# One matmul for both row parts in half of the first 64 keys, and 112 candidates in the second selection round

**Trace summary.** The page is one execution under the profiler, slowest core; times in us unless marked ns, Lnnn a source line. Parts: engine busy times, 40 slices in busy tenths (PEclk is TensorE's granted clock), DMA queues, the critical chain, the costliest instruction groups (busy, mean ns, idle before and its releaser), DMA issues.

```text
span 2135.7 us, 48900 instructions
## 1 busy us (share of the span) xinstructions
PE 2120.8 (99%) x14774; PEld 1842.3 (86%) x14774; DVE 1236.0 (58%) x2433; ACT 1188.8 (56%) x2287; POOL 1713.0 (80%) x1316
## 2 busy tenths in 40 slices
PE   9999999999999999999999999999999999999999
PEld 7878899999888888888878788999988888888887
DVE  5756448966666555423357564598665666554333
ACT  5555665555555545556555556655555555545565
POOL 7766678988788888888897576799888788888887
PEclk9999999999999999999999999999999999999999
DMA  7433445555545554555574344455555545555555
GB/s 288 158 127 129 148 148 174 181 177 177 166 158 167 168 173 163 194 196 188 190 257 149 119 137 139 149 183 181 180 166 167 166 166 167 168 174 195 191 186 177
DMA packets 101502, 367.87 MB, mean 172 GB/s; under 512 B 11568, under 2 KB 12848, under 8 KB 101168
## 3 DMA queue, kind: packets, MB, share of 16 engines
q1 hardware_dynamic: 97344, 354.46, 49.6%
q10 hardware_dynamic: 4080, 12.42, 1.6%
HBM read 365.78 MB, written 1.05 MB: 172 GB/s over the span
## 4 chain that ended last, share of the span: by engine, by line
PE 96%; DVE 1%; ACT 1%; issue 1%; POOL 1%; ACTq 0%; DVEq 0%; POOLq 0%
PE acc L1211 11%; PE acc L1297 11%; PE acc L1299 11%; PE acc L1298 11%; PE acc L1201 6%; PE acc L1202 6%; PE acc L1203 6%; PE acc L967 6%; PE acc L969 5%; PE acc L968 5%; PE acc L1210 5%; PE aux L1255 4%; PE aux L900 2%; PE aux L1078 1%; PE aux L1111 1%; PE acc L927 1%
## 5 line engine op out<-in xcount | busy, mean ns | idle before, releaser
L490 POOL TENSOR_TENSOR w_lo<-raw,w_hi 128x512 fp32r<-128x512 f32 x1312 | 1712.8, 1317 | 412.9 <-ACT w_hi L524 313.9
L524 ACT ACTIVATE w_hi<-raw 128x512 fp32r<-128x512 f32 x1348 | 843.7, 629 | 653.0 <-PE acc L969 177.8
L1297 PE MATMUL acc<-w_hi,eg 128*128 128x512 f32 x1024 | 402.6, 393 | 0.0
L1299 PE MATMUL acc<-w_hi,eg 128*128 128x512 f32 x1024 | 399.0, 390 | 0.0
L1298 PE MATMUL acc<-w_lo,eg 128*128 128x512 f32 x1024 | 398.5, 389 | 0.0
L1925 DVE TENSOR_TENSOR eg<-big,eg 128x256 fp32r<-128x256 f32 x256 | 166.8, 652 | 390.4 <-ACT eg L781 388.6
L1211 PE MATMUL acc<-h_rows,w_hi 128*128 128x512 f32 x1024 | 355.8, 397 | 0.0
L1201 PE MATMUL acc<-h_rows,w_hi 128*128 128x256 f32 x1024 | 290.4, 284 | 0.0
L1202 PE MATMUL acc<-h_rows,w_hi 128*128 128x256 f32 x1024 | 289.8, 283 | 0.0
L1203 PE MATMUL acc<-h_rows,w_lo 128*128 128x256 f32 x1024 | 289.8, 283 | 0.0
L1210 PE MATMUL acc<-h_rows,w_lo 128*128 128x256 f32 x896 | 249.7, 279 | 0.0
(11 more groups left out here) (270 smaller groups left out, 2978.1 us busy)
## 6 DMA issues: line engine op xcount, KB each, us to landing
raw<-stream_dram SPq DMA_DIRECT2D x674, 512.0 KB, 3.3
big<-parb_dram ACTq DMA_DIRECT2D x2, 2128.0 KB, 10.3
big<-mem_dram ACTq DMA_DIRECT2D x2, 1024.0 KB, 5.2
big<-pm_dram ACTq DMA_DIRECT2D x2, 768.0 KB, 15.9
X<-x_dram ACTq DMA_DIRECT2D x1, 1024.0 KB, 8.4
out_dram<-X SPq DMA_DIRECT2D x2, 512.0 KB, 2.9
big<-parr_dram ACTq DMA_DIRECT2D x2, 448.0 KB, 11.9
big<-mem_dram ACTq DMA_DIRECT2D x1, 512.0 KB, 4.9
```

The source lines that it names most:

```text
L490: nc.gpsimd.tensor_tensor(w_lo[:, k % SLOTS, :], raw[:, k // PER_CHUNK, k % PER_CHUNK, :], w_hi[:, k % SLOTS, :].bitcast(F32), ALU.subtrac ...
L524: nc.scalar.activation(w_hi[:, k % SLOTS, :], raw[:, (k // PER_CHUNK) % RAW, k % PER_CHUNK, :], ACT.Copy).then_inc(hi_ready, 1)
L1297: pe_.matmul(dst, eg[:, q % 2, 0, ts], w_hi[:, slot, :], start=start, stop=False)
L1299: ins = pe_.matmul(dst, eg[:, q % 2, 1, ts], w_hi[:, slot, :], start=False, stop=stop)
```

**Starting point.**

| what | before |
|---|---|
| time, median of 3 (lowest to highest) | 2136.8 us (2136.13 to 2137.11) |
| profiled execution: span | 2135.7 us |
| PE busy | 2120.8 us, 99% of the span |
| PE weight loads busy | 1842.3 us, 86% |
| POOL busy | 1713.0 us, 80% |
| DVE busy | 1236.0 us, 58% |
| ACT busy | 1188.8 us, 56% |
| chain of waits that ended last | PE 96%, DVE 1%, ACT 1%, issue 1%, POOL 1% |
| L490, POOL, w_lo, 128x512 | x1312, mean 1317 ns |
| L524, ACT, w_hi, 128x512 | x1348, mean 629 ns |
| L1916, DVE, sum of a key's two halves | x128, mean 692 ns |

**Task.**

```python
q = (ht @ wq).reshape(T, 8, 2, 64)
s1 = einsum('thd,kd->thk', q[:, :, 0], keys1)      # 128 keys
s2 = einsum('thd,kd->thk', q[:, :, 1], keys2)      # 128 keys
v1, i1 = top_k(s1, 16)
v2, i2 = top_k(s2, 16)
cand = (v1[..., :, None] + v2[..., None, :]).reshape(T, 8, 256)
cv, ci = top_k(cand, 16)
a = take_along_axis(i1, ci // 16, axis=-1)
b = take_along_axis(i2, ci % 16, axis=-1)
e = a * 128 + b
g = softmax(cv, axis=-1)
act = gelu(einsum('thkd,td->thk', u_tab[e], ht))
return einsum('thk,thkd->td', g * act, v_tab[e])
```

**Modification.** Keys with key modulo 4 equal to 0 or 2 below 64 now use `key_both` and `key_sum` (32 of 64 in each layer; the last 64 keys do so as before). VectorE's sums of these keys are put between its selection steps by a count of weights (`keys_between`), with the sums of keys 60 and 62 inside the loop that packs the slot parts. ScalarE makes two high parts ahead of a key's gelu instead of behind it. The second selection round has 4 x 16 + 12 x 4 = 112 candidates: the first four rows whole and four columns of the other twelve; the row and column of a candidate are worked out from its place. One `settle` (a semaphore increment) in the first round is gone.

```diff
@@ -110,6 +110,21 @@
 G_TOK = 8
 G_STEPS = S // G_TOK
 HALF = KEYS // 2
+SUMMED = (0, 2)
+FIRST_SUMS = HALF // 4 * len(SUMMED)
+SUMS = FIRST_SUMS + KEYS - HALF
+SPACING = 47
+NARROW = 4 * 16 + 12 * 4
+def in_halves(key):
+    return key >= HALF or key % 4 in SUMMED
+def sums_before(key):
+    return sum(in_halves(k) for k in range(key))
 LOAD_AT, MEM_AT = HALF + 4, (HALF + 20, HALF + 28, HALF + 36, HALF + 44)
 PARTS = 3
@@ -334,7 +352,7 @@
             xq_rows=1, xq_square=2, xq_sums=2,
             xq_sqrt=1, xs_ready=XH, xp_exp=XH,
             cv_ready=1, w_exp=1, w_ready=1,
-            u_sum=KEYS - HALF, u_out=KEYS, hot_a_made=2 * G_STEPS, hot_b_made=2 * G_STEPS, hot_w_made=2 * G_STEPS, g_full=2 * G_STEPS, g_out=2 * G_STEPS,
+            u_sum=SUMS, u_out=KEYS, hot_a_made=2 * G_STEPS, hot_b_made=2 * G_STEPS, hot_w_made=2 * G_STEPS, g_full=2 * G_STEPS, g_out=2 * G_STEPS,
             eg_hi=KEYS, eg_ready=KEYS,
             acc_free0=sum(v == 0 for v in PARITY.values()), acc_free1=sum(v == 1 for v in PARITY.values()))
         PRIMED = dict(layer_free=2, half_free=1, u_out=4, g_out=2, acc_free0=1, acc_free1=1)
@@ -766,12 +784,13 @@
                 def key_out(i, key):
-                    if key < HALF:
+                    if in_halves(key):
+                        per_body = 4 if key >= HALF else len(SUMMED)
+                        act.wait_ge(sig["u_sum"].sem, layer * SUMS + i * per_body + sums_before(key + 1))
+                        rows = key_rows(i, key)
+                    else:
                         act.wait_ge(used, layer * PIECES + i * 8 + (PROJ + SLOTS + 2 * (key + 1)))
                         rows = acc[:, key % 4, 0:S]
-                    else:
-                        act.wait_ge(sig["u_sum"].sem, layer * (KEYS - HALF) + i * 4 + (key + 1 - HALF))
-                        rows = key_rows(i, key)
                     nc.scalar.activation(key_rows(i, key), rows, ACT.Gelu_apprx_tanh).then_inc(sig["u_out"].sem, 1)
                 def key_hi(i, key):
@@ -788,14 +807,22 @@
                         hi(2)
                     with act.Fori(0, (k1 - k0) // 4 - 1) as i:
                         for q in range(4):
-                            key_out(i, k0 + q)
+                            if k0 == HALF:
+                                key_out(i, k0 + q)
                             for r in range(2):
                                 k = done[0] + 2 * q + r
                                 hi_piece(k, layer * TURNS + i * 16 + (k // PER_TURN + 1) * 16,
                                          layer * PIECES + i * 8 + (k + 1))
+                            if k0 < HALF:
+                                key_out(i, k0 + q)
                     done[0] += 2 * (k1 - k0) - 8
                     for q in range(4):
+                        late = k1 <= HALF and not (k1 == EXP_AT and q == 3) and not (k1 == HALF and q == 3)
+                        if late:
+                            hi(2)
                         key_out(0, k1 - 4 + q)
+                        if late:
+                            continue
                         if k1 == KEYS and q == 2:
                             a.wait("g_out", G_STEPS)
                             key_hi(0, 0)
@@ -1222,7 +1249,7 @@
                         for k in range(4):
                             kt = (r % 2) * 4 + k
                             rows_there("ff", kt)
-                            ins = key_in(r, kt)
+                            ins = (key_both if in_halves(r // 2) else key_in)(r, kt)
                         ins.then_inc(used, 1)
                 e.wait_block("pq0")
@@ -1281,7 +1308,7 @@
                                 pe_.wait_ge(sig["u_out"].sem, layer * KEYS + i * 4 + (k0 + q + 1))
                             pe_.wait_ge(lo_ready, layer * PIECES + i * 8 + (HELD + PROJ + 2 * k0 + r + 1))
                             for k in range(4):
-                                ins = (key_both if k0 == HALF else key_in)(r, kh * 4 + k)
+                                ins = (key_both if in_halves(k0 + q) else key_in)(r, kh * 4 + k)
                             ins.then_inc(used, 1)
@@ -1790,11 +1817,41 @@
                         d.step(V.tensor_copy(pqT[:, 4 * n + 2 * i:4 * n + 2 * i + 2, :],
                                              acc[:, PARITY[b] * 2 + i, :].rearrange("p (h s) -> p h s", h=2)), block=b if i else None)
+                def key_sum(i, key):
+                    dve.wait_ge(used, layer * PIECES + i * 8 + (PROJ + SLOTS + 2 * (key + 1)))
+                    at = slice(key, key + 1) if isinstance(i, int) else bass.ds(i * 4 + key, 1)
+                    V.tensor_reduce(experts[:, at, :].rearrange("p o t -> p (o t)"),
+                                    acc[:, key % 4, :].rearrange("p (n s) -> p s n", n=2),
+                                    AX.X, ALU.add).then_inc(sig["u_sum"].sem, 1)
+                next_key = [0]
+                def sum_keys(end):
+                    for key in range(next_key[0], end):
+                        if in_halves(key):
+                            key_sum(0, key)
+                    next_key[0] = max(next_key[0], end)
+                passed = [0]
+                def keys_between(weight):
+                    passed[0] += weight
+                    while passed[0] >= SPACING:
+                        passed[0] -= SPACING
+                        while not in_halves(next_key[0]):
+                            next_key[0] += 1
+                        if next_key[0] < EXP_AT:
+                            sum_keys(next_key[0] + 1)
                 read_queries(0)
                 for i in range(4):
                     lo_T(f"ff_T{i}", 2 * i, 2, C_FFN + 2 * i)
                 read_queries(1)
                 d.step(V.tensor_copy(ranks, iota16.unsqueeze(1).unsqueeze(3).broadcast_to((P, 2, TOPK, PH))))
+                sum_keys(2)
                 for t in range(T):
                     for i in range(4):
                         use = f"ps{t}_{i}"
@@ -1802,26 +1859,32 @@
                         d.step(V.tensor_scalar(rs[t][:, 4 * (i // 2):4 * (i // 2) + 4, i % 2, :],
                                                bank(use).rearrange("p (h k) -> p h k", h=4), ssx[:, t:t + 1], None, ALU.mult),
                                drains=use)
+                    if t == 0:
+                        sum_keys(4)
                 d.step(V.tensor_scalar(ranks_words, ranks.rearrange("p f j h -> p (f j h)").bitcast(U32), 0, None, ALU.bitwise_or))
                 for t in range(T):
                     for h in range(PH):
                         for f in range(2):
                             v = rs[t][:, h, f, :]
-                            d.settle()
                             d.step(V.max(tv[:, h, f, 0:8], v))
                             d.step(V.max_index(ti[:, h, f, 0:8], tv[:, h, f, 0:8], v))
                             d.step(V.match_replace(v, tv[:, h, f, 0:8], v, LOWEST))
                             d.step(V.max(tv[:, h, f, 8:16], v))
                             d.step(V.max_index(ti[:, h, f, 8:16], tv[:, h, f, 8:16], v))
+                            keys_between(19)
                     d.step(V.tensor_copy(tf, ti.rearrange("p h f k -> p f k h")))
                     d.step(V.tensor_scalar(tf_words, topf[:, 0:P].bitcast(U32), 0, None, ALU.bitwise_or))
                     d.step(V.tensor_copy(tv_ps, topv))
                     second = tv_ps.rearrange("p (h f k) -> p h f k", h=PH, f=2)[:, :, 1, :]
-                    d.step(V.tensor_tensor(cand, tv[:, :, 0, :].unsqueeze(3).broadcast_to((P, PH, 16, 16)),
-                                           second.unsqueeze(2).broadcast_to((P, PH, 16, 16)), ALU.add))
+                    for r0, r1, width, at in ((0, 4, 16, 0), (4, 16, 4, 64)):
+                        shape = (P, PH, r1 - r0, width)
+                        d.step(V.tensor_tensor(cand[:, :, at:at + (r1 - r0) * width].rearrange("p h (i j) -> p h i j", j=width),
+                                               tv[:, :, 0, r0:r1].unsqueeze(3).broadcast_to(shape),
+                                               second[:, :, 0:width].unsqueeze(2).broadcast_to(shape), ALU.add))
+                    keys_between(24)
                     for h in range(PH):
-                        v = cand[:, h].rearrange("p i j -> p (i j)")
+                        v = cand[:, h]
                         c = ci[:, h * 16:(h + 1) * 16]
                         w = cv[:, t, h, :]
                         d.step(V.max(w[:, 0:8], v))
@@ -1829,29 +1892,39 @@
                         d.step(V.match_replace(v, w[:, 0:8], v, LOWEST))
                         d.step(V.max(w[:, 8:16], v))
                         d.step(V.max_index(c[:, 8:16], w[:, 8:16], v))
-
-                    cik = cia.rearrange("p (h k) -> p k h", h=PH)
+                        keys_between(17)
...
+                    keys_between(22)
                     d.step(V.tensor_tensor(onehot.rearrange("p f j (k h) -> p f j k h", h=PH),
```

(27 more changed lines are left out.)

**Forecast.** The prediction took the kernel as bound by TensorE, busy 99% of the span. It summed 2136.8 - 5.8 + 6.6 + 0.5 = 2138.1 us and predicted 2138.0 us, with a range of 2132.0 to 2142.5 us.

**Effect.** Change in run time: +0.2%.

The changed kernel takes 2141.45 us (median of 12 runs, 2140.01 to 2144.10), the kernel before 2137.34 us (12 runs, 2136.13 to 2138.88). The ratio is 1.002, with a 95% interval of 1.0013 to 1.0028: slower by 4.1 us. The profiled execution has a span of 2141.7 us and a time of its own of 2143.51 us, near the upper end of the runs; the profiled execution of the kernel before has a span of 2135.7 us.

The account below looks back on a forecast made before the run.

Parts of the forecast that it names:

- the wait: End of key 63: VectorE sums key 62 before packing weight parts, stalling TensorE 3.3 us a layer, 6.6 us in two.
- the saving: Keys below 64: 64 keys moved to one 512-column and one 256-column matmul, 2.79 instead of 2.88 us each, 5.8 us.
- late sums: Start of the stage: VectorE sums keys about 5 us late, close to what the weight ring can bear; 0.5 us added.
- The selection gives nothing by itself: VectorE's shorter selection rounds, off the chain in that stage, give nothing by themselves.
- the shorter round pays for about 0.7 us of each new sum: On VectorE, the shorter second selection round was said to pay for about 0.7 us of each new key sum.

Follow-up runs that it names:

- all of the packing's end ahead of TensorE: The kernel before with one added wait: VectorE waits for the end of key 63 before the packing; 2153.71 us, ratio 1.0074.

**Why the prediction held in its range: the wait right, the saving too large, a term missing.**

The main cause of the measured outcome is that VectorE sums key 62 (a key is a block of 128 experts) before it has packed the slots, that is, before it has made the operands of TensorE's first two weight steps; this delays TensorE by 3.1 us in each layer. With that sum moved behind the packing, and nothing else changed, the kernel took 2134.38 us instead of 2141.45, and was faster than the kernel before (2137.32) by 2.9 us. With the wait for key 62 alone added to the kernel before it took 2147.50 us. The predicted time, 2138.0 us with a range of 2132.0 to 2142.5, was 3.45 us too low; the range held the measured 2141.45 with 1.05 us to spare, and three of the twelve runs lie above it. Of the 3.45 us, 0.5 lie in the time of the kernel before, which the prediction took at 2136.8 us and twelve runs put at 2137.34. As a sum of changes it forecast -5.8 for the saving, +6.6 for the wait and +0.5 for late sums, +1.3 us in all. The runs give -4.1, +6.3 and 0, and 1.9 us more for which the prediction has no term: +4.1 us. That the time came as near as it did is in part luck: the wait and the late sums together were set 0.8 us too high, which made up for a part of the saving's 1.7 us and of the missing 1.9.

The new wait, right. The prediction took VectorE's last 6.14 us of packing, started them after key 62 and its sum, and forecast 3.3 us of stall a layer. The trace has gaps of 1.76 and 1.06 us, ahead of the first and the second weight step, with a delay of the second of 3.13 us.

The saving, mis-sized. The prediction took 64 keys x 0.09 us = 5.8 us, with 2.79 us for a key in the new form, as the keys from 64 on have it. Between keys of the old form it takes 2.82 us against 2.88, so 64 x 0.06 = 4 us; in the first layer 2.1 us of it show, by the delay of 3.13 us and a stage that got 1.0 us longer. The price of a form was read in a stage of one form and carried to a stage where it alternates.

Late sums at the start of the stage, wrong but small. The prediction added 0.5 us for sums some 5 us late. ScalarE did wait up to 2.4 us for a sum, but from key 6 to key 58 pairs of keys followed each other every 5.66 to 5.70 us, and TensorE had no gap. The slack held. It is not much larger: with 256 candidates in the second round the sums came so late that TensorE waited 9.8 us in nine waits for low parts, and the kernel took 2159.69 us.

The selection gives nothing by itself, right: with the shorter round and no sums the kernel took 2138.24 us, no difference by its interval of 0.9994 to 1.0012. The remark that the shorter round pays for about 0.7 us of each new sum, their whole price, is too high: it saves VectorE 25 us, 0.4 us for each of the 64. The sum does not use it.

The clock, missing. The prediction priced a gap of TensorE at its length. In the profiled execution the granted clock fell from full to half in the second layer, ahead of the end of its second gap, and that layer's stage of keys 64 to 127 and the weight step before it took 3.7 us longer. It does not happen in every execution. With the wait alone added to the kernel before, the profiled execution without a fall took 2143.60 us and the one with a fall in one layer 2147.49 us. Of the changed kernel's 12 runs, five had a mean granted clock of 0.998, as the profiled one, and a median of 2142.55 us; the seven with more have one of 2140.77 us. The waits less the saving give 6.3 - 4.1 = +2.2 us; the measured difference is +4.1. Of the remaining 1.9 us the clock accounts for 0.7 by these medians (2141.45 less 2140.77). The seven runs with the higher clock still lie 3.4 us above the kernel before, 1.2 us more than the waits less the saving, and what these are is open. Only profiled executions show the clock against time, so for the median the clock's share is argued and not shown. The 1.2 us are less than the spread of the runs of the kernel before, 2136.13 to 2138.88 us. The Trainium skill, "TensorE: Matmul & The Clock Gate", section "What's actually happening", says that the gate knows only half and full rate; by the rows at 0.50 and 1.00 these traces agree. It also says that the number of slow matmuls at the start of a kernel varies between runs of the same kernel; what varies here is a fall in the middle of a kernel, which came in one layer and not in the other, and no run here looks at the start.

**What to carry to other kernels.**

When a small task is put between the steps of an off-path engine, look at the end of its chain and not only at its load: VectorE was idle for a fifth of the stage before the change (busy for 147.1 of 189.5 us), yet a wait placed 6 us ahead of what TensorE needs next cost more than the whole saving, 6.3 us against 4.1. Put such a task behind the last step on which the bound engine depends, as far as its buffer allows. A gap in a saturated TensorE costs its length, and at times again as much in lost clock (3.1 us of delay and 3.7 us of clock in one layer here). The price of a form of work is best read where it has the same neighbours as after the change.

**What the runs showed of the hardware that had not been expected.**

Gaps as short as 1.76 and 1.06 us, with 0.86 us of small matmuls between them, went with some 6.8 us at the half clock in one layer and with none in the other, in one execution of one kernel (the second trace of the kernel before with the wait for key 62 added: 0.50 from 498 to 502 us, 1.00 from 1562 to 1566). The fall came ahead of the end of the second gap. A gap of 4.60 us had the fall in both layers. A single gap of 2.05 us, in the kernel with 256 candidates, was followed by the half clock for some 3.4 us (0.50 from 1452 to 1454 us), and one of 2.06 us in its first layer was not (1.00 from 380 to 384 us).

The loss can go on a little after the clock is back. In the layer with the fall, the groups of four keys then followed each other every 12.72 us (512.56 to 525.28), with a granted clock of 1.00; in the layer without it, every 12.66 us (1575.56 to 1588.22). Over the stage that is about 1 us of the 3.7. The changed kernel's second layer shows the same. It does not come with every fall: with all of the packing's end ahead of TensorE, both layers had some 6.8 us at half clock, and the groups then came every 12.73 us in the first and every 12.66 us in the second. What makes them slower is open.
